# Four modulation steps of a layer moved from TensorE to VectorE in a four-layer model kernel

## The chip, the core and the metric

The kernel runs as one program on one core of a Trainium2 chip. Its engines work side by side: TensorE (PE) multiplies matrices into PSUM, VectorE (DVE) and ScalarE (ACT) work element by element, SyncE (SP) issues the transfers from memory. They meet at semaphores. The metric is the device time of one execution in microseconds (us); lower is better. Everything is in 32-bit floats.

## The reference

A sequence of 256 tokens with 1024 features passes through four layers. The first two are of one block, whose parts are scaled and shifted by a modulation vector that comes from a condition `c` (1 x 1024), a weight `ada_w` (1024 x 6144 for each layer) and a bias:

```python
mod = silu(c) @ ada_w[l] + ada_b[l]          # six vectors of 1024 for layer l
shift, scale, gate, shift2, scale2, gate2 = split(mod, 6)
h = rms_norm(x, norm_mix[l]) * (1 + scale) + shift
x = x + gate * mixer_l(h)                    # l = 0: delta rule and sparse attention; l = 1: gated linear attention
x = x + gate2 * hier_moe(modulate(rms_norm(x, norm_ffn[l]), shift2, scale2))   # 32 experts, 2 per token
```

(In the names of the program; cut from the reference.) The delta rule of layer 0 works in chunks of 64 tokens for four heads of 128. For each chunk it needs the inverse of a unit lower triangular matrix:

```python
tmat = triangular_solve(eye + lmat, eye)     # per chunk and head
w, u = tmat @ (kb * exp(gc)), tmat @ (v * beta)
for each chunk:  v_new = u - w @ state;  o = qg @ state + aqk @ v_new;  state = state * exp(gl) + kd.T @ v_new
```

Layers 3 and 4 are another block with three attentions and another set of experts; the change doesn't touch them.

## The kernel before

**Staging.** All activations stay in on-chip memory with the features (or a chunk's rows) on the 128 partitions. Weights come in blocks of 128 x 4096 words (2 MB) into a ring of six slots; the experts' weights come in parts of 1.5 MB into the same ring and into a few early buffers. SyncE issues the transfers in the order in which the weights are used. A transfer waits until its slot is given back: by TensorE (`unit_done`) or, for blocks that VectorE uses, by VectorE (`mod_ready`). The early buffers of an expert stage are filled when the mixer's output is ready (`mix_ready`). Each engine's order of work is written out by hand; there is no scheduler.

**Modulation.** One step handles 512 of the 6144 columns of `ada_w[l]`, so a layer has 12 steps (`ADA`), the first four of which (`ADA_FIRST`) give shift and scale of the mixer. There are two ways to do a step.

- On TensorE: `pe_ada_rows` (L675) multiplies the eight blocks of 128 rows of the weight with the matching column of silu(c), repeated 32 times, in four column groups of the array (8 products of 32x512). `act_ada_rows` copies the result, `pe_ada_columns` (L684) turns it by four transposes, `act_ada_columns` picks the columns, and `dve_ada` (L739) adds the four groups and the bias later on.
- On VectorE: `dve_mod_sums` (L754) forms the weighted sum of the eight blocks in eight operations, each on 128x512. After eight steps `pe_mod_rows` (L767) sums over the partitions by products with ones, ScalarE copies, `pe_mod_columns` turns, `dve_mod` adds the bias.

Layer 0 does its first four steps on TensorE at the very start and the other eight on VectorE during the mixer's projections. Layer 1 does its last eight on VectorE during its own mixer. Its first four are done on TensorE during layer 0's inverse, long before their use at the end of the first expert stage, where `dve_finish` (L2488) calls `dve_ada`.

**The inverse.** `pe_inverse` (L1498), `dve_inverse` (L1552) and `act_delta_ada` (L1619) hold eight matrices of 128x128 (two tiles of tokens, four heads) and go through levels. At each level TensorE forms eight products for one or two sides (`each`, L1487, or `pe_wide`, L1495), then VectorE adds or copies 128x1024 out of PSUM and ScalarE copies the other side. Between the levels stand the steps `pe_ada`. At the end four sums in place (L1582), half by half, then eight transposes (L1549), then the scan `pe_delta_scan` (L1586) with `dve_delta_scan` (L1642): four chunks, each with a product with the state, a subtraction on VectorE, a product for the new state, and the outputs. Behind it come the output product (`pe_out`, L909) and the experts.

## Time and profile before

| what | value |
|---|---|
| median of 3 runs | 2353.69 us (2351.64 to 2354.48) |
| profiled execution | 2355.05 us, its span 2353.4 us |
| TensorE busy | 2086.1 us (89% of the span) |
| weight loads of TensorE | 1316.5 us (56%) |
| VectorE busy | 705.4 us (30%) |
| ScalarE busy | 426.8 us (18%) |
| memory read | 769.75 MB, mean 328 GB/s |
| mean granted TensorE clock | 0.993 |

The shares are means over stages of different kinds. The chain that ended last is 68% TensorE and 25% transfers, nearly all of the latter the experts' parts. In the rows below a product of 32-bit floats stands as two records, so x16 is eight products. Times are from the start of the span.

### The profile page before, as it was taken

The page shows a single profiled execution, that of the slowest core. Times are in us where ns is not written, and L with a number is a line of the kernel's source. Part 1 is how long each engine was busy: PE and PEld are TensorE (multiplying, and loading weights), DVE is VectorE, ACT ScalarE, POOL GpSimd, SP SyncE. Part 2 cuts the span into 40 slices and gives each one's busy share as a digit, 9 for nine tenths or more (in the row PEclk, how much of TensorE's full clock was granted, in tenths as well). Part 3 has the DMA queues.
Part 4 walks back from the last instruction along what each step waited for, and adds up shares of the span by engine and source line. Part 5 has one row for each costly group of instructions (what it writes and reads, how often), then busy time and mean ns, then how long its engine had stood idle before and what let it go on. Part 6 is the DMA issues. An engine that isn't in the chain of part 4 may idle for free.

```text
span 2353.4 us, 31035 instructions
## 1 busy us (share of the span) xinstructions
PE 2086.1 (89%) x13318; PEld 1316.5 (56%) x13319; DVE 705.4 (30%) x1483; ACT 426.8 (18%) x820; POOL 0.2 (0%) x4
## 2 busy tenths in 40 slices
PE   7998998766768999877676899999999999999997
PEld 4687743323335684332232468886554778885553
DVE  3984321100105722110010244323211643224213
ACT  2242110000001212000000124212211233103111
POOL 0000000000000000000000000000000000000000
PEclk9999999999999999999999999999999999999999
DMA  9755589999999868999999942229999642249996
GB/s 400 300 195 200 240 369 420 425 427 426 427 425 413 361 263 341 423 426 426 427 426 426 425 187 105 79 82 423 424 426 424 264 157 108 107 196 422 425 424 266
DMA packets 69095, 772.53 MB, mean 328 GB/s; under 512 B 7664, under 2 KB 8176, under 8 KB 10608
## 3 DMA queue, kind: packets, MB, share of 16 engines
q1 hardware_dynamic: 68688, 770.57, 79.0%
q8 instruction: 88, 1.44, 0.2%
q10 hardware_dynamic: 288, 0.26, 0.0%
q14 instruction: 31, 0.25, 0.0%
HBM read 769.75 MB, written 1.05 MB: 328 GB/s over the span
## 4 chain that ended last, share of the span: by engine, by line
PE 68%; DMA 25%; DVE 5%; ACT 1%; issue 0%; SPq 0%; ACTq 0%; DVEq 0%
DMA slab<-in_triples 24%; PE psum L577 17%; PE psum L609 12%; PE psum L2303 9%; PE psum L2335 8%; PE psum L2217 5%; PE psum L922 5%; DMA slab<-in_dense 2%; DVE slab L761 2%; PE psum L2231 1%; PE psum L1487 1%; PE psum L2264 1%; PE psum L2243 1%; PE psum L2277 1%; PE psum L975 1%; PE psum L2271 1%
## 5 line engine op out<-in xcount | busy, mean ns | idle before, releaser
L2303 PE MATMUL psum<-slab 128*32 128x512 f32 (+1 forms) x3840 | 458.2, 599 | 206.1 <-DMA slab<-in_triples 194.5
L577 PE MATMUL psum<-slab 128*128 128x128 f32 (+4 forms) x2584 | 463.8, 337 | 1.9 <-ACT slab L3149 1.9
L577 PEld LDWEIGHTS psum<-slab 128*128 128x128 f32 (+2 forms) x2584 | 378.3, 189 | 107.4 <-issue 72.9
L2303 PEld LDWEIGHTS psum<-slab 128*32 128x32 f32 x3840 | 148.4, 110 | 511.5 <-DMA slab<-in_triples 292.0
L609 PE MATMUL psum<-slab 128*128 128x256 f32 x1504 | 332.0, 380 | 1.7 <-DVE slab L2513 0.7
L609 PEld LDWEIGHTS psum<-slab 128*128 128x128 f32 x1504 | 283.4, 189 | 50.0 <-issue 7.2
L2335 PE MATMUL psum<-slab 128*32 128x512 f32 (+1 forms) x1920 | 223.0, 596 | 0.6 <-DMA slab<-in_triples 0.6
L2374 DVE TENSOR_TENSOR slab<-psum,slab 128x512 f32<-128x512 f32 (+1 forms) x44 | 24.6, 558 | 623.9 <-PE psum L2303 478.8
L2217 PE MATMUL psum<-slab 128*128 128x256 f32 x704 | 167.9, 380 | 1.2 <-DVE slab L2378 1.2
L2217 PEld LDWEIGHTS psum<-slab 128*128 128x128 f32 x704 | 126.1, 189 | 20.9 <-issue 5.0
L2344 ACT ACTIVATE slab<-psum,slab 128x128 f32<-128x128 f32 x176 | 66.1, 456 | 315.8 <-PE psum L577 315.8
L2335 PEld LDWEIGHTS psum<-slab 128*32 128x32 f32 x1920 | 53.9, 109 | 117.4 <-issue 110.1
L922 PE MATMUL psum<-slab 128*128 128x256 f32 x512 | 115.1, 381 | 0.0
L2360 ACT ACTIVATE slab<-psum 128x512 f32<-128x512 f32 (+1 forms) x44 | 21.6, 490 | 506.0 <-PE psum L2303 482.9
L922 PEld LDWEIGHTS psum<-slab 128*128 128x128 f32 x512 | 95.8, 189 | 17.0 <-issue 3.7
L2351 DVE TENSOR_SCALAR slab<-psum,slab 128x128 f32<-128x128 f32 x176 | 60.1, 403 | 124.3 <-PE psum L577 124.3
L2378 DVE COPY slab<-psum 128x256 f32<-128x256 f32 x44 | 18.7, 424 | 233.8 <-PE psum L2277 233.8
L761 DVE SCALAR_TENSOR_TENSOR slab<-slab 128x512 f32<-128x512 f32 x112 | 84.2, 752 | 4.0
L3167 DVE TENSOR_TENSOR slab<-psum,slab 128x1024 f32<-128x1024 f32 x16 | 19.6, 1224 | 160.6 <-PE psum L577 160.6
L624 ACT ACTIVATE slab<-psum 128x512 f32<-128x512 f32 (+2 forms) x44 | 24.8, 568 | 216.8 <-PE psum L609 159.2
L2399 DVE COPY slab<-psum 128x512 f32<-128x512 f32 x44 | 30.4, 692 | 102.1 <-PE psum L2335 92.9
L2366 ACT ACTIVATE slab<-psum 128x512 f32<-128x512 f32 x44 | 26.3, 597 | 170.9 <-PE psum L2335 159.4
(443 smaller groups left out, 1440.5 us busy)
## 6 DMA issues: line engine op xcount, KB each, us to landing
slab<-in_triples SPq DMA_DIRECT2D x360, 1536.0 KB, 25.9
slab<-in_dense SPq DMA_DIRECT2D x73, 2048.0 KB, 10.8
slab<-in_pairs SPq DMA_DIRECT2D x14, 2048.0 KB, 8.5
slab<-in_pairs SPq DMA_DIRECT2D x4, 1024.0 KB, 26.5
slab<-in_dense SPq DMA_DIRECT2D x2, 1680.0 KB, 26.1
slab<-in_vec SPq DMA_DIRECT2D x1, 2589.5 KB, 32.8
slab<-in_pairs SPq DMA_DIRECT2D x8, 256.0 KB, 25.5
slab<-in_pairs SPq DMA_DIRECT2D x4, 512.0 KB, 10.0
```

The costliest lines, as they stand in the source:

```text
L577: ins = mm(out_ap, lhs, rhs, start=(n == 0), stop=(n == len(pairs) - 1), skip_group_check=True)
L609: ins = mm(psum[:, b, S * j:S * j + S], narrow(s, width)[:, k, c0 + P * j:c0 + P * j + P], src[:, k, :], start=(k == 0), stop=(k == KD - 1 ...
L624: return A.activation(dst, src, func, **kw).then_inc(sems["lin_read"], 1)
L761: ins = V.scalar_tensor_tensor(out=acc, in0=w[:, k, :], scalar=silc[:, k:k + 1], in1=acc, op0=ALU.mult, op1=ALU.add)
L922: ins = mm(psum[:, b, S * j:S * j + S], sl(w[n // 2], KD)[:, k, c0:c0 + P], src[:, k, :], start=(part is early and j == 0 and k == early[0 ...
L2217: ins = mm(y[:, c, :], ysl[:, P * c:P * c + P], gatedT, start=begin and c % 2 == 0, stop=False, skip_group_check=True)
L2303: ins = mm(psum[WIN * g:WIN * g + WIN, n, :], xg[:, k, WIN * g:WIN * g + WIN], weights_of(w, j, g, extra), start=(k == 0), stop=(k == KD - ...
L2335: ins = mm(psum[WIN * g:WIN * g + WIN, 2 + half, :], hidT[:, f, WIN * g:WIN * g + WIN], weights_of(w, j, g, extra), start=(f == 0), stop=( ...
L2344: ins = A.activation(xg[:, k, :], banks(2, 1, 4, P)[:, k, :], ACT.Identity, scale=gain[:, k:k + 1], bias=shift[:, k:k + 1])
L2351: ins = V.tensor_scalar(xg[:, k, :], banks(3, 1, 4, P)[:, k - 4, :], gain[:, k:k + 1], shift[:, k:k + 1], ALU.mult, ALU.add)
L2366: A.activation(ysl[:, 0:512], psum[:, 2, :], ACT.Copy).then_inc(sems["half_ready"], 1)
L2399: V.tensor_copy(ysl[:, 512:], psum[:, 3, :]).then_inc(sems["results_ready"], 1)
```

## The change

Layer 1's first four modulation steps are done on VectorE. `dve_mod_part` does some of a step's eight operations, and `dve_inverse` calls it between its level operations, 32 operations in eleven places. The weight blocks are the same, in the same order; they are now given back by `mod_ready`. `pe_next_rows` sums the four results over the partitions at the head of `pe_delta_scan`, `act_next_rows` copies, `pe_next_columns` turns them inside the scan behind the outputs of the second chunk, and `dve_next_mod` adds the bias at the end of `dve_delta_scan`. The calls of `pe_ada` in `pe_inverse`, of `act_ada` in `act_delta_ada` and of `dve_ada` in `dve_finish` go. The numbers by which the blocks and units are counted follow.

```diff
+        def dve_mod_part(q, l, j, first, last):
+            if first == 0:
+                q.mod_slot = own_slot(q, "p")
+            w, acc = sl(q.mod_slot, KD), mod_sum(l, j)
+            for k in range(first, last):
+                if k == 0:
+                    ins = V.tensor_scalar(acc, w[:, 0, :], silc[:, 0:1], None, ALU.mult)
+                else:
+                    ins = V.scalar_tensor_tensor(out=acc, in0=w[:, k, :], scalar=silc[:, k:k + 1], in1=acc,
+                                                 op0=ALU.mult, op1=ALU.add)
+                if k < KD - 1:
+                    ins.then_inc(sems["dve_step"], 1)
+                    q.e.wait_ge(sems["dve_step"], q.due("dve_step"))
+                else:
+                    ins.then_inc(sems["mod_ready"], 1)
+
+        def pe_next_rows(q, bank):
+            q.e.wait_ge(sems["mod_ready"], q.due("mod_ready", ADA_FIRST))
+            for g in range(ADA_FIRST):
+                ins = mm(psum[32 * g:32 * g + 32, bank, :], ones[:, 0:32], mod_sum(0, MODS + g), start=True, stop=True,
+                         skip_group_check=True)
+            ins.then_inc(sems["mod_rows"], 1)
...
@@ pe_inverse
             q.e.wait_ge(sems["kv_ready"], q.due("kv_ready"))
-            pe_ada(q, 1, 6)
             q.e.wait_ge(sems["tri_read"], q.due("tri_read"))
...
-            pe_ada(q, 1, 6)
...
-            pe_ada_last(q)
...
-            pe_ada(q, 1, 2)
...
-            pe_ada(q, 1, 2)
@@ dve_inverse
             V.tensor_tensor(Pt, over(ident, TH), Lt, ALU.subtract)
+            dve_mod_part(q, 0, 8, 0, 4)
...
+            dve_mod_part(q, 0, 10, 0, 6)
             q.skip("tri_read", 7)
             for op in (ALU.subtract, ALU.add):
                 for n, half in enumerate(HALVES):
                     q.e.wait_ge(sems["tri_ready"], q.due("tri_ready"))
                     own = kv[:, half[0]:half[-1] + 1, :]
                     V.tensor_tensor(own, own, wide[:, half[0]:half[-1] + 1, :], op).then_inc(sems["tri_read"], 1)
+                    if op == ALU.subtract and n == 0:
+                        dve_mod_part(q, 0, 10, 6, 8)
+                    elif op == ALU.subtract:
+                        dve_mod_part(q, 0, 11, 0, 3)
+                    else:
+                        dve_mod_part(q, 0, 11, 3 + 3 * n, min(6 + 3 * n, KD))
@@ pe_delta_scan
-            pe_ada_last(q)
+            pe_next_rows(q, 2)
             q.e.wait_ge(sems["act_copied"], q.due("act_copied", 2))
...
                 if c > 0:
                     ins.then_inc(sems["scan_out"], 1)
+                if c == 1:
+                    pe_next_columns(q, 3)
                 if c < NCH - 1:
@@ act_delta_ada
-            act_ada(q, 1, 6)
...
+            act_next_rows(q, 2)
@@ dve_delta_scan
             q.skip("state_ready", NCH - 2)
+            dve_next_mod(q, 3)
@@ dve_finish
-                dve_ada(q, 1, ADA_FIRST, 0, 16)
                 dve_coef(q, 0, v("norm_mix1"))
```

TensorE's instructions in the first levels of the inverse, before. L785 turns layer 0's vectors, L1487 and L1495 are the levels' products, L680 and L687 the row products and transposes of a modulation step:

```order
L785 MATMUL psum<-slab 128x4 x8
L1487 MATMUL psum<-slab 128x128 x40
L680 MATMUL psum<-slab 32x512 x8
L1487 MATMUL psum<-slab 128x128 x16
L680 MATMUL psum<-slab 32x512 x8
L687 MATMUL psum<-slab 128x128 x4
L1487 MATMUL psum<-slab 128x128 x8
L687 MATMUL psum<-slab 128x128 x4
L1487 MATMUL psum<-slab 128x128 x16
L1495 MATMUL psum<-slab 128x256 x8
```

And after, where the levels' products are L1530 and L1538 (L828 is the former L785):

```order
L828 MATMUL psum<-slab 128x4 x8
L1530 MATMUL psum<-slab 128x128 x80
L1538 MATMUL psum<-slab 128x256 x8
L1530 MATMUL psum<-slab 128x128 x8
L1538 MATMUL psum<-slab 128x256 x16
```

The levels' products now follow each other with nothing between them.

TensorE's instructions from the last wide products to the first chunks of the scan, before. L1549 are the last transposes, L1600 and L1595 the scan's state products:

```order
L1495 MATMUL psum<-slab 128x256 x8
L680 MATMUL psum<-slab 32x512 x8
L687 MATMUL psum<-slab 128x128 x4
L1549 MATMUL psum<-slab 128x128 x8
L687 MATMUL psum<-slab 128x128 x4
L1600 MATMUL psum<-slab 128x128 x4
L1595 MATMUL psum<-slab 128x128 x4
L1600 MATMUL psum<-slab 128x128 x4
```

And after (L1585 are the last transposes, L776 the new row products, L1649 and L1644 the state products):

```order
L1538 MATMUL psum<-slab 128x256 x16
L1585 MATMUL psum<-slab 128x128 x8
L776 MATMUL psum<-slab 32x512 x4
L1649 MATMUL psum<-slab 128x128 x4
L1644 MATMUL psum<-slab 128x128 x4
L1649 MATMUL psum<-slab 128x128 x4
```

The row products stand ahead of all products of the scan.

VectorE's instructions from the last two copies (L1575, L1576) to the value copy ahead of the scan (L1643), before, with the four sums in place in one row:

```order
L1573 MEMSET slab 64x512
L1575 COPY slab<-psum 128x1024
L1576 COPY slab<-psum 128x1024
L1582 TENSOR_TENSOR slab<-slab,psum 128x1024 x4
L1643 COPY slab<-slab 64x512
```

And after, from the second copy (L1618) to the value copy (L1688); L763 and L765 are the operations of the modulation steps and L1625 the sums:

```order
L1618 COPY slab<-psum 128x1024
L763 TENSOR_SCALAR slab<-slab 128x512
L765 SCALAR_TENSOR_TENSOR slab<-slab 128x512 x5
L1625 TENSOR_TENSOR slab<-slab,psum 128x1024
L765 SCALAR_TENSOR_TENSOR slab<-slab 128x512 x2
L1625 TENSOR_TENSOR slab<-slab,psum 128x1024
L763 TENSOR_SCALAR slab<-slab 128x512
L765 SCALAR_TENSOR_TENSOR slab<-slab 128x512 x2
L1625 TENSOR_TENSOR slab<-slab,psum 128x1024
L765 SCALAR_TENSOR_TENSOR slab<-slab 128x512 x3
L1625 TENSOR_TENSOR slab<-slab,psum 128x1024
L765 SCALAR_TENSOR_TENSOR slab<-slab 128x512 x2
L1688 COPY slab<-slab 64x512
```

Each of the four sums is now followed by two or three operations of a step.

## Rows read from the trace of the kernel before

**Rows 1.** Windows: from and to, length, busy per engine (x instructions), clock, DMA share, GB/s.

```profile
299.00:302.00 3.00, 3.00 (x15) 1.01 (x16) 2.74 (x12) 1.07 (x1) 0.00 (x0) 1.00 0.03 11
380.00:400.00 20.00, 14.09 (x124) 4.53 (x120) 1.71 (x4) 0.69 (x2) 0.00 (x0) 1.00 1.01 426
```

**Rows 2.** Timeline of SyncE: start, length, line, transfer, count.

```profile
172.71 1.28 SPq L399 DMA_DIRECT2D slab<-in_dense  x3
...
202.16 32.29 SPq L399 DMA_DIRECT2D slab<-in_pairs  x4
263.98 1.97 SPq L430 DMA_DIRECT2D slab<-in_triples  x4
...
302.64 117.13 SPq L466 DMA_DIRECT2D slab<-in_triples  x36
```

**Rows 3.** Timeline of TensorE in the inverse and the scan, idle time in brackets.

```profile
180.71 1.93 PE L771 MATMUL psum<-slab 128*32 128x512 f32 x16
...
184.03 1.84 PE L785 MATMUL psum<-slab 128*128 128x4 f32 x16
...
200.17 1.92 PE L680 MATMUL psum<-slab 128*32 128x512 f32 x16
202.03 3.84 PE L1487 MATMUL psum<-slab 128*128 128x128 f32 x32
...
208.14 1.95 PE L1487 MATMUL psum<-slab 128*128 128x128 f32 x16
...
221.16 2.05 PE L1487 MATMUL psum<-slab 128*128 128x128 f32 x16 [2.45 <-DVE slab L1576]
...
226.62 1.92 PE L680 MATMUL psum<-slab 128*32 128x512 f32 x16
...
236.26 1.16 PE L1600 MATMUL psum<-slab 128*128 128x128 f32 x8 [0.30 <-ACT slab L1627]
...
244.64 1.11 PE L1595 MATMUL psum<-slab 128*128 128x128 f32 x8
```

**Rows 4.** Timeline of VectorE in the same stretch.

```profile
193.34 1.22 DVE L1561 COPY slab<-psum 128x1024 f32<-128x1024 f32 x1 [5.51 <-PE psum L1487]
...
200.35 1.23 DVE L1566 COPY slab<-psum 128x1024 f32<-128x1024 f32 x1 [2.58 <-PE psum L1487]
...
205.90 1.23 DVE L1569 TENSOR_TENSOR slab<-psum,slab 128x1024 f32<-128x1024 f32 x1 [3.20 <-PE psum L1487]
210.13 1.22 DVE L1571 TENSOR_TENSOR slab<-psum,slab 128x1024 f32<-128x1024 f32 x1 [3.00 <-PE psum L1487]
...
218.75 1.23 DVE L1575 COPY slab<-psum 128x1024 f32<-128x1024 f32 x1 [5.64 <-PE psum L1495]
219.90 1.21 DVE L1576 COPY slab<-psum 128x1024 f32<-128x1024 f32 x1
224.99 1.22 DVE L1582 TENSOR_TENSOR slab<-slab,psum 128x1024 f32<-128x1024 f32 x1 [3.88 <-PE psum L1495]
...
233.50 0.42 DVE L1643 COPY slab<-slab 64x512 f32<-64x512 f32 x1
...
242.32 1.12 DVE L1657 SCALAR_TENSOR_TENSOR slab<-slab,psum 128x128 f32<-128x128 f32 x4 [2.10 <-PE psum L1600]
```

**Rows 5.** Timeline of VectorE: one whole modulation step in layer 1's mixer.

```profile
757.23 0.48 DVE L758 TENSOR_SCALAR slab<-slab 128x512 f32<-128x512 f32 x1
757.75 5.48 DVE L761 SCALAR_TENSOR_TENSOR slab<-slab 128x512 f32<-128x512 f32 x7
```

**Rows 6.** Windows in the scan, columns as in rows 1; the clock stands behind the engines.

```profile
238.00:240.00 2.00, 1.16 (x8) 0.97 (x8) 0.68 (x2) 0.00 (x0) 0.00 (x0) 1.00 1.00 418
240.00:242.00 2.00, 1.72 (x8) 1.72 (x9) 0.23 (x1) 0.00 (x0) 0.00 (x0) 0.60 0.31 131
242.00:244.00 2.00, 2.00 (x12) 2.00 (x11) 1.12 (x4) 0.00 (x0) 0.00 (x0) 0.55 0.00 0
```

**Rows 7.** Timeline of VectorE at the end of the first expert stage.

```profile
739.43 0.22 DVE L744 TENSOR_REDUCE slab<-slab 128x16 f32<-128x64 f32 x1
739.69 0.17 DVE L746 TENSOR_TENSOR slab<-slab 128x16 f32<-128x16 f32 x1
...
740.27 0.87 DVE L2513 SCALAR_TENSOR_TENSOR slab<-slab,psum 128x256 f32<-128x256 f32 x2 [0.21 <-PE psum L2463]
```

More of the change, by code:

```diff
@@ L351, in build @@
         EVEN_IN_FREE = [2, 5, 7, 9, 11, 13, 15, 17]
-        EVEN_FREE = [18 + j for j in range(ADA_FIRST)] + [23, 25]
-        EVEN_UNITS = 25
+        EVEN_FREE = [19, 21]
+        EVEN_UNITS = 21
         GLA_IN_FREE = [1, 3, 5, 7, 9, 11, 13]
@@ L789, in dve_mod @@
         def dve_mod(q, l, bank):
-            q.skip("ada_columns", ADA_FIRST)
+            if l == 0:
+                q.skip("ada_columns", ADA_FIRST)
             q.e.wait_ge(sems["ada_columns"], q.due("ada_columns"))
@@ L1567, in dve_inverse @@
             V.tensor_tensor(Pt, b42, Pt, ALU.add).then_inc(sems["tri_read"], 1)
+            dve_mod_part(q, 0, 8, 6, 8)
+            dve_mod_part(q, 0, 9, 0, 2)
             q.e.wait_ge(sems["tri_ready"], q.due("tri_ready"))
             V.tensor_tensor(Pt, b42, Pt, ALU.add).then_inc(sems["tri_read"], 1)
+            dve_mod_part(q, 0, 9, 2, 4)
             q.e.wait_ge(sems["tri_ready"], q.due("tri_ready"))
@@ L2000, in dve_gla @@
             q.skip("unit_done", 13)
-            for _ in range(ADA_FIRST + 2):
+            for _ in range(2):
                 pass_slot(q)
```

37 lines of the change are left out of this document (23 added, 14 removed).

## The prediction

> **What bounds the kernel now.** I read the windows first. From 380 us on TensorE is busy only 14.09 of 20 us while the DMA moves 426 GB/s; between 299 and 302 us it is the other way round, with TensorE busy 3.00 of 3 us and a DMA share of 0.03 [rows 1]. The reader is to see an expert stage bound by its weight stream, and ahead of it a point at which the stream stands still: every buffer is full. SyncE's rows say what starts it again: four transfers at 263.98 us, which wait for the mixer's output, and the long run of 36 from 302.64 us, which waits for TensorE's products of the expert pair [rows 2]. So what delays TensorE in the first mixer delays the stream and the end one for one; no later stage is fed from before. The question is what the change does to the start of the delta rule's scan (236.26 us, rows 3) and to its length.
>
> Inside the inverse TensorE and VectorE take turns: each level is a TensorE product, then a VectorE sum or copy. TensorE fills part of its waits with the four modulation steps (L680, 1.92 us each, and the transposes behind them) [rows 3]. VectorE waits 5.51, 2.58, 3.20, 3.00, 5.64 and 3.88 us ahead of its level operations, but its last four sums (L1582, 1.22 us each) all lie between 224.99 and the value copy at 233.50 [rows 4].
>
> **The price of one step on VectorE.** The same operations run for the eight other steps of a layer: a tensor_scalar, 0.52 us from its start to the next, and seven dependent scalar_tensor_tensor in 5.48 us. One lasts 0.75 us, so their pitch is (5.48 - 0.75)/6 = 0.79 us [rows 5]. The Trainium skill (VectorE: DVE Perf Modes, The DRAIN you can't avoid) holds that a semaphore behind each operation costs nothing extra; here the pitch is 0.04 us above the duration, so the trace has a small price for it. By the rule the string priced below would be some 0.5 us shorter.
>
> **First half: 1.3 us gained.** I follow the chain. (a) The first four operations lie in the 5.51 us wait (2.9 us), the next two in the wait of 2.58 us (1.6 us): covered. (b) The L680 at 200.17 goes, so TensorE takes up the next level when VectorE's copy (200.35 + 1.23) ends, at 201.6 instead of 202.03, and is done at 205.5. VectorE carries four parts (2.9 us) from 202.7 to 205.6, so its sum L1569 starts at 205.6, not 205.90. (c) The second L680 and the transposes behind it held TensorE until 208.14, although the sum was ready at 205.90 + 1.23 = 207.13. Without them TensorE goes on at 206.85: 1.3 us earlier. (d) This lead stays through L1571, the products and the two copies, of which the second (L1576) ends at 219.8 instead of 221.1. The two parts behind L1569 (1.6 us of 3.00) and the four behind the memset (3.1 us of 5.64) are covered.
>
> **Second half: VectorE becomes the chain.** Behind L1576 VectorE has, without a rest: six operations 4.45 us, sum 1.22, two 1.57, sum 1.22, three 2.09, sum 1.22, three 2.36, sum 1.22, two 1.57: together 16.9 us. From 219.8 that ends at 236.8; the value copy L1643 that follows stood at 233.50. TensorE needs less than before (the L680 at 226.62 and its like are gone), so it waits: its last four transposes can start only at 235.4, but that no longer decides. What decides is new: the row products stand ahead of the scan and wait for the last part. Behind this wait on TensorE is queued the whole scan. They are four products of 32x512. Eight such took 1.93 us (L771, rows 3), four take 0.95 at the higher clock, so the scan starts at 236.85 + 0.05 + 0.95 = 237.9 instead of 236.26: **+1.6 us**. So of the 1.3 us lead nothing is left, and 1.6 are lost.
>
> **The columns: +0.9 us.** Their four products are put into the scan behind the outputs of the second chunk. There TensorE went straight from the outputs to the next state product at 244.64, while VectorE had had its state ready since 242.32 + 1.12 = 243.44 [rows 3, 4]. TensorE is the later one, so they are added in full: eight of them take 1.84 us (L785, rows 3), four 0.92.
>
> **What costs or gives nothing.** ScalarE loses eight copies and gains one, none of them awaited where it counts. VectorE gains one sum of 16 columns behind its last step of the scan, where it has to wait for TensorE's outputs. At the end of the first expert stage a reduction and a sum of 16 columns go from VectorE; VectorE waited for TensorE's rows behind them (0.21 us ahead of L2513), so this wait becomes longer and nothing is earlier [rows 7]; gone that cover, they are worth 0.4 us. The transfers are the same in the same order. The last of the four weight blocks was issued by 172.71 + 1.28 us with two others, 6 MB in 15 us at 426 GB/s, so they are there by 189; VectorE asks for them at 188, 204, 220 and 228 (the earlier ones were issued earlier) and never waits. The pair blocks that take their slots start at 204, 215, 227 and 237 instead of 202 to 234 [rows 2], and are first used at 299.
>
> **The clock.** At 2.4 GHz the sum is +2.5 us. But the granted clock falls to 1.2 GHz for stretches. One lies in the scan: 0.60 in the window from 240 us, 0.55 in that from 242, so (0.8 + 0.9)/0.5 = 3.4 us at half speed; just ahead TensorE was busy 1.16 of 2 us [rows 6]. TensorE was busy 1.72 and 2.00 of 2 us in it, so it cost about 1.5 us. With the change TensorE has, between 230 and 236.9, only eight transposes to do. I expect the fall there, so that the row products (0.95) and the scan's first four (0.95, L1600) run at half speed: +1.9. The fall inside the scan may then stay (0) or be gone (-1.5). The ends of this term are +0.4 and +1.9; I take +1.0, near the middle, since no row is nearer to one of them. In the first half no fall is expected: the waits there are 1.3 to 1.6 us, and one of 2.45 us (ahead of 221.16, rows 3) brought none.
>
> The Trainium skill (TensorE: Matmul & The Clock Gate, HAM oscillation — how this bites in real kernels) says that the clock falls in a long unbroken wait, and that the work after it starts slow. In this trace TensorE waited no more than 0.85 us at once in the scan ahead of the fall at 240.4, so the trace shows a fall that the rule doesn't cover. By the rule alone the scan's fall is not tied to its short waits, and the change's wait of about 3 us is harmless or costs the 1.9: +2.5 or +4.4 us for the whole. Both lie in the main case below.
>
> **Sum.** +1.6 at the scan's start, +0.9 for the columns, +1.0 for the clock: **+3.5 us**, on the profiled execution's 2355.05 us (span 2353.4). That execution lies 1.4 us above the median of the runs, 2353.69, so I forecast 2353.7 + 3.5 = 2357.2 us.
>
> **The rivals.**
> 1. *The clock turns out well.* The row products run at full speed and the scan's fall is gone: 2.5 - 1.5 = +1.0, between 0 and +2; 2354.7. For it: a low stretch doesn't stand at a fixed place of the code. Against: the long thin stretch just ahead of the row products.
> 2. *Slower for certain.* TensorE's three new waits between 200 and 211 us bring a fall of their own. One such stretch at half speed, 3.4 us, costs up to 1.7; with the slow rows that is 2.5 + 1.9 + 1.7 = +6.1; 2359.8. It decides if the granted clock in 200 to 214 us is below 1. For it: the fillers are what kept TensorE at work there, and the scan's fall came behind waits of 0.85 us. Against: the wait of 2.45 us that did nothing.
> 3. *Faster.* VectorE's parts fit after all, and each sum follows TensorE at once. Then the two pairs of sums end at 226.6 and 230.4 and the scan starts at 231.6 + 0.95 = 232.6 instead of 236.26: -3.7, and with the columns -2.8; 2350.9. It needs the string behind L1576 to be over 5 us shorter than 16.9. Against: the pitch of 0.79 [rows 5], which nothing in the change shortens.
>
> **How the numbers follow.** Main case (+2 to +5) 0.62, rival 1 0.18, rival 2 0.13, rival 3 0.04, something else 0.03. A measurement of this kernel tells about 0.2% from no change, that is 4.7 us. Above +4.7 lie rival 2 and a fifth of the main case: 0.26. Below -4.7 lies almost nothing: 0.03. Within: 0.71. The range reaches from -0.2 to +7.3 us: it takes in rivals 1 and 2 with their spread and leaves out rival 3.
>
> **What would show it.** In the changed profile: 32 operations of the kind of rows 5 between 187 and 237 us with the pitch of 0.79; the second copy ending near 219.8; the four sums starting at about 224.3, 227.1, 230.5 and 234.1; the first scan product near 237.9 (238.8 at the low clock); the column products between the second chunk's outputs and the next state product; the four transfers of 263.98 and the run of 302.64 later by 2.5 to 4.5 us, and so the end. I am wrong if the stream starts later and the end doesn't move, if VectorE waits for a weight block, or if the first half's lead isn't there.

## The result and the profile after

| what | before | after |
|---|---|---|
| median of 5 runs | 2352.98 us (2351.64 to 2354.48) | 2363.54 us (2361.28 to 2367.02) |
| ratio | | 1.0044, 95% interval 1.0033 to 1.0055 |
| profiled execution, its span | 2355.05, 2353.4 us | 2363.72, 2362.0 us |
| TensorE busy | 2086.1 us | 2080.0 us |
| VectorE busy | 705.4 us | 727.5 us |
| mean granted TensorE clock | 0.993 | 0.992 |

The kernel became slower by 10.6 us, where +3.5 was forecast and +7.3 was the end of the range.

VectorE's timeline after the change (start, length, line, operation, count, idle time ahead). L1618 is the second copy (L1576 before), L1625 the four sums, L763 and L765 the moved steps, L1688 the value copy:

```profile
217.31 1.22 DVE L1618 COPY slab<-psum 128x1024 f32<-128x1024 f32 x1
218.44 0.48 DVE L763 TENSOR_SCALAR slab<-slab 128x512 f32<-128x512 f32 x1
218.96 3.90 DVE L765 SCALAR_TENSOR_TENSOR slab<-slab 128x512 f32<-128x512 f32 x5
222.89 1.22 DVE L1625 TENSOR_TENSOR slab<-slab,psum 128x1024 f32<-128x1024 f32 x1
...
225.47 1.22 DVE L1625 TENSOR_TENSOR slab<-slab,psum 128x1024 f32<-128x1024 f32 x1
...
228.69 1.22 DVE L1625 TENSOR_TENSOR slab<-slab,psum 128x1024 f32<-128x1024 f32 x1
...
232.19 1.22 DVE L1625 TENSOR_TENSOR slab<-slab,psum 128x1024 f32<-128x1024 f32 x1
233.32 1.53 DVE L765 SCALAR_TENSOR_TENSOR slab<-slab 128x512 f32<-128x512 f32 x2
234.77 0.41 DVE L1688 COPY slab<-slab 64x512 f32<-64x512 f32 x1
```

Five operations take 3.90 us, a pitch of (3.90 - 0.75)/4 = 0.79, and no row from the second copy to the value copy has idle time: VectorE works from 217.31 to 234.77 without a rest, where it waited 3.88 us ahead of the first sum before [rows 4]. TensorE beside it; L1585 are the last transposes, L776 the row products, L1649 and L1644 products of the scan:

```profile
226.74 2.00 PE L1538 MATMUL psum<-slab 128*128 128x256 f32 x8 [0.52 <-DVE slab L1625]
229.97 0.66 PE L1585 MATMUL psum<-slab 128*128 128x128 f32 x4 [1.22 <-DVE slab L1625]
233.46 0.76 PE L1585 MATMUL psum<-slab 128*128 128x128 f32 x4 [2.83 <-DVE slab L1625]
234.91 1.94 PE L776 MATMUL psum<-slab 128*32 128x512 f32 x8 [0.69 <-DVE slab L765]
236.78 2.08 PE L1649 MATMUL psum<-slab 128*128 128x128 f32 x8
239.71 2.07 PE L1644 MATMUL psum<-slab 128*128 128x128 f32 x8 [0.85 <-DVE slab L1691]
242.63 2.08 PE L1649 MATMUL psum<-slab 128*128 128x128 f32 x8 [0.85 <-DVE slab L1697]
```

The waits of 1.22 and 2.83 us are new, and behind them the products last almost twice as long: four of the scan's took 1.16 us before [rows 3] and take 2.08 here. The windows (columns as in rows 1, the clock behind the engines) show the level:

```profile
232.00:234.00 2.00, 0.54 (x4) 0.42 (x4) 1.97 (x3) 0.00 (x0) 0.00 (x0) 0.97 0.02 8
234.00:236.00 2.00, 1.31 (x10) 0.20 (x8) 1.15 (x3) 0.60 (x1) 0.00 (x0) 0.50 0.41 74
...
238.00:240.00 2.00, 1.15 (x6) 0.85 (x5) 0.69 (x1) 0.00 (x0) 0.00 (x0) 0.50 0.95 401
...
244.00:246.00 2.00, 2.00 (x12) 2.00 (x11) 1.12 (x4) 0.00 (x0) 0.00 (x0) 0.50 0.00 0
246.00:248.00 2.00, 2.00 (x14) 2.00 (x13) 0.00 (x0) 0.00 (x0) 0.00 (x0) 0.62 0.00 0
```

From 233.9 to 247.5 us, 13.7 us long, TensorE has 1.2 GHz; the stretch in rows 6 was 3.4 us long. It covers the row products and the first half of the scan (236.8 to 256.9 us). The stream follows (SyncE's timeline, the rows that answer rows 2; the window ends at 320 us, so the second row counts only what begins ahead of that):

```profile
267.92 2.00 SPq L430 DMA_DIRECT2D slab<-in_triples  x4
...
306.58 10.63 SPq L466 DMA_DIRECT2D slab<-in_triples  x5
```

It starts 3.94 us later at both places (263.98 and 302.64 before). VectorE's first residual sum of the first expert stage, 740.27 in rows 7, stands at 744.28, 4.0 later. In between the delay is smaller: the stream's transfer of 400.8 us starts at 403.1, and up to 689 us they stand 2.3 to 2.8 us later; by 724 us the 4.0 are back. But the end is 8.6 us later. The last weight transfers start at 2284.04 before and at 2289.04 after (+5.0), the output's at 2347.72 and 2356.38 (+8.7). So 3.7 us come in behind that. First TensorE before, then after, at the last group of experts (L2303 and L2349 are the same code); the kernel before has only waits for transfers here, the changed one a wait that the profile names issue, a time in which it shows nothing that TensorE waits for:

```profile
2313.47 1.92 PE L2335 MATMUL psum<-slab 128*32 128x512 f32 x16
2315.22 3.62 PE L2303 MATMUL psum<-slab 128*32 128x512 f32 x32
2320.44 2.01 PE L2303 MATMUL psum<-slab 128*32 128x512 f32 x16 [1.61 <-DMA slab<-in_triples]
```

```profile
2318.47 1.92 PE L2381 MATMUL psum<-slab 128*32 128x512 f32 x16
2325.72 9.09 PE L2349 MATMUL psum<-slab 128*32 128x512 f32 x64 [5.33 <-issue]
```

Not all of the 3.7 us is this wait. The 64 records behind it last 9.09 us, while 32 of the same kind last 3.62 us before: some 1.8 us too many. Here, too, the clock is at its lower level:

```profile
2326.00:2328.00 2.00, 2.00 (x12) 0.85 (x10) 0.00 (x0) 0.00 (x0) 0.00 (x0) 0.50 1.02 430
```

What fills the wait is a branch. Each expert stage has one ahead of its last triple (`pe_over`), so there are four; the view of its line gives their shortest, median and longest duration in ns, before and after:

```profile
L2576 PEldq COMPARE_BRANCH  x4: 344/3144/6232, 687.2 to 2313.9; - x4
L2621 PEldq COMPARE_BRANCH  x4: 334/394/6152, 690.0 to 2318.9; - x4
```

Before, two of the four last some 6 us, in the first two stages, and the last one 0.34; after, only the last one lasts 6.15 us. The waits of the kernel before stand at the same code as in the changed kernel, and waits for transfers come behind them and take them up:

```profile
693.88 7.17 PE L2303 MATMUL psum<-slab 128*32 128x512 f32 x48 [4.91 <-issue]
701.28 2.01 PE L2303 MATMUL psum<-slab 128*32 128x512 f32 x16 [0.22 <-DMA slab<-in_triples]
704.97 2.01 PE L2303 MATMUL psum<-slab 128*32 128x512 f32 x16 [1.69 <-DMA slab<-in_triples]
```

### The profile page after: what moved, and what is told of

It reads as the page before. It is cut to its first block, busy times and chain, and to the rows that moved or that the text cites. A ratio compares the mean times of both kernels' runs of the same rounds, so it can differ in the third digit from the quotient of the medians.

```text
span 2362.0 us, 30935 instructions
## 1 busy us (share of the span) xinstructions
PE 2080.0 (88%) x13254; PEld 1314.6 (56%) x13255; DVE 727.5 (31%) x1514; ACT 424.9 (18%) x813; POOL 0.2 (0%) x4
## 4 chain that ended last, share of the span: by engine, by line
PE 67%; DMA 25%; DVE 6%; ACT 1%; issue 1%; SPq 0%; ACTq 0%; DVEq 0%
DMA slab<-in_triples 23%; PE psum L577 17%; PE psum L609 12%; PE psum L2349 9%; PE psum L2381 8%; PE psum L2263 5%; PE psum L966 5%; DMA slab<-in_dense 2%; DVE slab L804 2%; PE psum L2277 1%; PE psum L2310 1%; PE psum L1530 1%; PE psum L2289 1%; PE psum L2323 1%; PE psum L1019 1%
## 5 line engine op out<-in xcount | busy, mean ns | idle before, releaser
L2349 PE MATMUL psum<-slab 128*32 128x512 f32 (+1 forms) x3840 | 456.6, 597 | 212.2 <-DMA slab<-in_triples 206.8
L2349 PEld LDWEIGHTS psum<-slab 128*32 128x32 f32 x3840 | 147.7, 110 | 516.8 <-DMA slab<-in_triples 307.6
## 6 DMA issues: line engine op xcount, KB each, us to landing
slab<-in_pairs SPq DMA_DIRECT2D x4, 512.0 KB, 10.6
```

The costliest lines, as they stand in the source:

```text
L2349: ins = mm(psum[WIN * g:WIN * g + WIN, n, :], xg[:, k, WIN * g:WIN * g + WIN], weights_of(w, j, g, extra), start=(k == 0), stop=(k == KD - ...
```

## The experiments

The theory that these traces suggest: **K**, the thin work of TensorE ahead of the scan brings the clock down, and that costs most; **C** (later called P), the long branch, that is the wait named issue, depends on where the code lies, since the change takes 129 instructions from TensorE (a 32-bit product counts four, a transpose two). The rival of K is **S**, VectorE's string and the new work ahead of and in the scan cost what they cost at full clock, and the rest is chance.

All ratios are against the kernel before on the same chip. Most kernels were brought to TensorE's instruction count of the kernel before by small products at this place (called padding below):

```diff
+            if m == 0:
+                for _ in range(n):
+                    mm(psum[0:32, 0, 0:4], ident[:, 0:32], ident[:, 0:4], start=True, stop=True, ...)
             pe_over(q.e, m, src, 4 if kind == 1 else 2, q.value("gatedT_ready") + 1,
```

**a_pad**: the changed kernel with 129 such instructions.

> The changed kernel with 32 tiny TensorE products and one more wait put just ahead of the branch of the first expert stage, where TensorE waits for weights anyway: so many instructions (129) as the change took from TensorE's program, so every branch behind stands at its old place again. Theory C (code placement): the changed kernel's wait of 5.3 us (issue) ahead of the last triple of the last expert stage is gone and the same wait is back in the first two expert stages, where it is hidden; 2363.5 - 3.7 = 2359.8 us. Theory K (clock and VectorE's string in the first mixer are all): no change, 2363.5 us.

2361.51 us, ratio 1.0037 (1.0024 to 1.0050). The wait is gone from the last stage and stands in the first two, as in the kernel before; from the last weight transfers' start to the output (the tail, below) it is 63.52 us (63.68 before, 67.34 after). The time hardly moved, where C alone expected 3.7 us less. That the padding has a price of its own is not shown (b_pad256, below, puts it between nothing and 4 us for twice as many instructions).

**b_shift**: the kernel before with 127 instructions more.

> The kernel before with 127 instructions added at the same spot. If the placement acts with a period of 256 instructions, 127 more stand where 129 fewer do: theory C then expects the wait of 5 us in the last expert stage and 2353.0 + 3.7 = 2356.7 us. With another period it could fall anywhere; theory K expects 2353.0 us, within 0.5.

2357.6 us, 1.0020 (1.0009 to 1.0031), slower clear of noise. A wait of 5.4 us stands in the last stage, and the tail is 67.13 us. **b_pad256**, the kernel before with 256 instructions more, tests the period and the padding's price:

> The kernel before with 256 small TensorE instructions (64 products of 32x4) put ahead of the first expert stage; nothing is left out. Theory P (what counts is the position of the code modulo 256 instructions): the waits named issue stand where they do in the kernel before (stages 1 and 2, not in the last), so only the price of the padding shows, and it is an upper bound for what the 129 padding instructions cost in the other kernels: 0 to 2 us, 1.0000 to 1.0009. Rival (the period is not 256 and the shift of 127 hit the last stage by another rule): a wait of about 5 us in another stage, and if it is in the last, 3.5 us more.

2354.9 us, 1.0009 (0.9999 to 1.0018). The waits are where they are before (6.32 and 5.10 us in the first two stages, none in the last), the tail is 63.56 us, and the middle part (from the early transfers to the last ones) 1.85 us longer than before. In the time it can't be told from b_shift either, as the intervals overlap; what tells them apart is the trace: a shift by 256 restores the picture, one by 127 doesn't. That the period is 256 is not shown by one such shift. The pages count what the queue of instructions moved, packets and MB, the first line in the kernel before and the changed one, the second in b_shift and b_pad256:

```profile
q8 instruction: 88, 1.44, 0.2%
q8 instruction: 89, 1.46, 0.2%
```

**a_warm**: fillers whose results nobody uses, in TensorE's waits, and padding to the old count.

```diff
+        def pe_filler(n, bank=3):
+            for _ in range(n):
+                mm(psum[:, bank, 256:512], ident, view(VEC, 256), start=True, stop=True, ...)
@@ pe_inverse
             for half in HALVES:
+                pe_filler(2 if half[0] == 0 else 5)
                 q.e.wait_ge(sems["tri_read"], q.due("tri_read"))
@@ pe_delta_scan
+            pe_filler(1)
             pe_next_rows(q, 2)
...
+                if c > 0:
+                    pe_filler(1, 3 if c < 2 else 2)
                 q.e.wait_ge(sems["vnew_ready"], q.due("vnew_ready"))
...
+                if c == 0:
+                    pe_filler(1)
```

> The changed kernel with twelve products of 128x256 on otherwise idle time of TensorE (2 ahead of the first four transposes, 5 ahead of the other four, 1 ahead of the row products, 4 in the waits of the scan), and placement as before. Theory K: the stretch at half clock of 13.7 us (234 to 247) is gone, so the row products, three state products and the outputs take 4 to 5 us less; the four early transfers start at 263.5 instead of 267.9 us; time 4.5 below a_pad. Rival D (only VectorE's string and the wait for it decide): 0 to 1 us below a_pad, the transfers at 267 us.

2353.08 us, 1.0007 (0.9997 to 1.0017): 7.1 us less than a_pad by the ratios, 8.4 by the medians, from twelve useless products. No stretch of low clock is left in the mixer. K holds. From layer 0's row products to the early transfers it is 80.96 us instead of 86.14, so the trace accounts for 5.2 us, near the 4.5 expected; where the rest of the medians' gain comes from is not shown. Which fillers do it was tried apart. **a_fill_inv** has only the eight ahead of the scan:

> The padded changed kernel with only the eight fillers ahead of the scan: in TensorE's waits before the last transposes and before the row products; none in the scan. Nothing is left out. Theory W (the waits of 1.22 and 2.83 us ahead of the transposes and the thin work between bring the long low stretch): it doesn't start at 233; the row products take 1.06 us instead of 1.94, and at most a stretch of 3.4 us comes inside the scan as in the kernel before. 5 to 7 us under the padded changed kernel (1.0037): 1.0008 to 1.0016. Rival (the scan's own thin work is what brings it down): a low stretch starts a few us later inside the scan, and the gain is under 3 us.

2353.62 us, 1.0003 (0.9993 to 1.0013), as good as all twelve. TensorE's timeline, with L1544 the fillers and L1656 and L1651 the scan:

```profile
227.46 2.32 PE L1544 MATMUL psum<-slab 128*128 128x256 f32 x10
230.45 0.66 PE L1591 MATMUL psum<-slab 128*128 128x128 f32 x4 [0.67 <-DVE slab L1631]
230.94 0.60 PE L1544 MATMUL psum<-slab 128*128 128x256 f32 x2
231.90 1.06 PE L776 MATMUL psum<-slab 128*32 128x512 f32 x8 [0.36 <-DVE slab L765]
232.90 1.16 PE L1656 MATMUL psum<-slab 128*128 128x128 f32 x8
234.91 1.16 PE L1651 MATMUL psum<-slab 128*128 128x128 f32 x8 [0.85 <-DVE slab L1698]
```

The string is as long as in the changed kernel, the row products take 1.06 us instead of 1.94, and the scan keeps its waits of 0.85 us without a fall. **a_fill_scan** has only the four inside the scan:

> The padded changed kernel with only the four fillers inside the scan. Nothing is left out. Theory W: the low stretch starts near 233 as before, but ends sooner, since the scan now has work in its waits; the row products at half speed, 1.0 to 3 us gained of the 7 to 8. Rival: the stretch is as long as before (13.7 us) and the fillers at half speed (1 us each instead of 0.5, in waits of 0.85) make the scan longer: 1.0040 or more.

2355.63 us, 1.0007 (0.9997 to 1.0016). The stretch starts just ahead of the row products, which take 1.93 us, and ends after 6.8 us instead of 13.7.

**none**: how much there is to gain at all, with the four steps left out and the result therefore not the reference's.

> Layer 1's first four modulation steps are left out altogether on every engine (VectorE only gives the blocks back), so layer 1 works with layer 0's vectors; placement as before. It prices what the steps cost in either kernel. By the chain of the rows: the scan starts at 231.7 instead of 236.3 us, the early transfers at 259.4 instead of 264.0, the time is 4.6 us below the kernel before, 2348.4 us. If TensorE's steps were hidden in the kernel before, it is equal to it, 2353.0 us.

2348.11 us, 0.9980 (0.9971 to 0.9989).

**a_short**: the string alone. Each moved step keeps two of its eight operations, so its result is not the reference's either:

```diff
-            for k in range(first, last):
+            for k in [k for k in range(first, last) if k in (0, KD - 1)]:
```

> The changed kernel with 129 small TensorE instructions put ahead of the first expert stage, so that its later code lies where that of the kernel before does, and with only the first and the last of the eight VectorE operations of each of the four moved steps (24 of 32 operations are left out, so layer 1's first vectors are not the reference's). Theory S, VectorE's string sets the scan's start: behind the second copy only 4 of 16 operations are left, so the four sums follow TensorE and the row products start near 229.5 us instead of 234.9, 5.4 us earlier, and the end with them; TensorE's waits get shorter by it, so the long low stretch of the clock should be shorter too, which gives 2 to 4 us more. That is 7 to 9 us under the padded changed kernel, 0.0 to -2 us against the kernel before. Rival, the string is not what decides and only the clock does: the low stretch of 13.7 us from 233 stays, and the time falls by the 5.4 us at most, to 2 us above the kernel before.

2348.93 us, 0.9980 (0.9971 to 0.9989): 13 us under a_pad, more than the 7 to 9 expected. In the traces the row products start at 228.16, a little earlier than the 229.5 of the expectation; the scan begins 6.4 us earlier, and from there to the early transfers it is 26.99 us instead of 31.30. There is no low stretch in the mixer and no filler: the last wait ahead of the row products is 0.88 us instead of 2.83. So the string is the cause of both losses, the late scan and, by the waits that it makes for TensorE, the slow one: a_fill_inv keeps the string and loses only the second.

**a_late**: the string kept, the row and column products moved into TensorE's waits of 0.85 us in the scan.

```diff
@@ pe_delta_scan
-            pe_next_rows(q, 2)
...
+                if c == 2:
+                    pe_next_rows(q, 2)
+                if c == 3:
+                    pe_next_columns(q, 3)
                 q.e.wait_ge(sems["vnew_ready"], q.due("vnew_ready"))
...
-                if c == 1:
-                    pe_next_columns(q, 3)
```

> The padded changed kernel (129 small instructions ahead of the first expert stage), VectorE as in the change, but the row products moved from ahead of the scan into TensorE's wait for the third chunk's difference, and the column products into its wait for the fourth chunk's. Nothing is left out. Theory R (rows and columns each lie in full on the path, 0.95 and 0.92 us at full clock, 1.94 and 1.0 as traced): the scan's first product follows the value copy at 235.2 instead of 236.8, and the columns' 1 us goes: 2 to 3 us under the padded changed kernel, which stood 7.8 us above the kernel before. The long low stretch of the clock should remain, since VectorE's string is as long as before. Rival: the waits of 0.85 us don't cover the products at the low clock (1.9 us), and the gain is under 1.5 us. Another: with more work in the scan's waits the clock comes back sooner and the gain is 4 us or more.

2358.95 us, 1.0018 (1.0008 to 1.0027): 4.5 us under a_pad by the ratios. The scan's first product follows 0.56 us behind the value copy instead of 2.00, and the low stretch is 10.2 us long. Both mechanisms of the expectation are in it. From the second copy to the early transfers the traces differ by 1.9 us (48.84 and 50.76); the rest of the 4.5 is not shown, and the two intervals overlap.

**b_warm**: the kernel before with the four fillers of the scan.

> The kernel before with four filler products (128x256 each, 0.5 us, results unused) in TensorE's waits of the scan: ahead of the first state and in the wait for each chunk's difference. Nothing is left out; 16 instructions are added. Theory K (thin work in the scan brings the clock down): the low stretch at 240.4 us goes, and with it about 1.5 us: 0.9990 to 0.9997 of the kernel before. Rival (the fillers lie partly on the path and the clock falls elsewhere): same or slower by up to 1 us. It also says whether the gain of the fillers in the changed kernel was one that the kernel before could have had too: of 8 us there, at most 1.5 here.

2353.06 us, 0.9997 (0.9988 to 1.0006). The stretch in the scan is gone, and from the scan's first product to the early transfers it is 26.1 us instead of 27.7. In the time this can't be told from nothing.

**a_spread**: the 32 operations dealt out by VectorE's waits, row and column products as in a_late, five fillers, padding to the old count.

```diff
@@ dve_inverse
-            dve_mod_part(q, 0, 8, 0, 4)
+            dve_mod_part(q, 0, 8, 0, 5)
...
-            dve_mod_part(q, 0, 9, 4, 8)
+            dve_mod_part(q, 0, 9, 6, 8)
+            dve_mod_part(q, 0, 10, 0, 5)
...
-            dve_mod_part(q, 0, 10, 0, 6)
+            dve_mod_part(q, 0, 10, 5, 8)
+            dve_mod_part(q, 0, 11, 0, 2)
...
-                    if op == ALU.subtract and n == 0:
-                        dve_mod_part(q, 0, 10, 6, 8)
...
@@ dve_delta_scan, behind the value copy; the last three one by one in the waits for chunks 1 and 2
+            dve_mod_part(q, 0, 11, 2, 5)
```

> Changed kernel, nothing left out, with the 32 VectorE operations dealt out by the waits of the trace: 21 ahead of the second copy (instead of 16), 5 between it and the first sum, none between the sums, 3 behind the value copy and 3 in VectorE's waits of the scan; row products in TensorE's wait for the third chunk's difference, column products in that for the fourth; five filler products for the clock, padded to the instruction count of the kernel before. Theory S + R + K together: the scan's first product near 228 us (232.9 in the changed kernel with fillers, 236.26 before), columns covered, no low stretch in the mixer; 5 us under the changed kernel with fillers, which stood at 1.0007: about 0.9980 (2348 to 2349 us), close to the kernel that leaves these steps out (0.9980). Rival: the operations in the first half push the level sums behind TensorE (0.79 us each where the wait was shorter), and the gain is 2 us or less: 0.9995.

2349.57 us, 0.9979 (0.9970 to 0.9988). It computes the same as the kernel before and is faster than both. The four sums (L1633) now follow TensorE, with the operations behind the value copy:

```profile
222.06 1.22 DVE L1633 TENSOR_TENSOR slab<-slab,psum 128x1024 f32<-128x1024 f32 x1 [2.18 <-PE psum L1538]
223.72 1.22 DVE L1633 TENSOR_TENSOR slab<-slab,psum 128x1024 f32<-128x1024 f32 x1 [0.44 <-PE psum L1538]
225.46 1.22 DVE L1633 TENSOR_TENSOR slab<-slab,psum 128x1024 f32<-128x1024 f32 x1 [0.51 <-PE psum L1538]
227.19 1.22 DVE L1633 TENSOR_TENSOR slab<-slab,psum 128x1024 f32<-128x1024 f32 x1 [0.52 <-PE psum L1538]
...
228.79 2.31 DVE L765 SCALAR_TENSOR_TENSOR slab<-slab 128x512 f32<-128x512 f32 x3
```

In the time nothing is left between it and the kernel that leaves these steps out (0.9980); in the traces that kernel reaches the early transfers 2.8 us sooner (the table below), and a_spread still has a low stretch of 3.4 us, at 217.3. Dealing out, moved products and fillers are not tried apart here. **a_spread_bare** is the same without the padding, so its code lies 20 instructions from the changed kernel's place:

> The kernel with the operations dealt out by the waits and with five fillers, without the padding: its later code lies 20 instructions behind that of the changed kernel, 109 ahead of that of the kernel before. Nothing is left out. Theory P: the place of the last stage's branch is within 20 instructions of where the changed kernel had the wait of 5.3 us; if the wait belongs to a range of places wider than that, it is there again and the time is 3 us above the padded one (2352.5, 0.9993 of before); if the range is narrower, the wait is gone from the last stage, the padding isn't needed, and the time is that of the padded one or 1 us less (0.9975 to 0.9980).

2349.5 us, 0.9983 (0.9973 to 0.9992). The last stage has a wait of 1.92 us named issue, not 5.3, and a tail of 63.5 us: at this place the wait is short enough to vanish in the wait for the transfers. Was that the place? **a_place20** puts the same 20 into the changed kernel, **a_again** is the changed kernel itself beside it:

> The changed kernel with 20 small TensorE instructions (5 products of 32x4) ahead of the first expert stage; nothing is left out. Theory P (the wait belongs to the place of the code): the wait of 5.3 us in the last stage is gone, from the last weight transfers' start to the output it is 63.6 us instead of 67.3, and the time is 3 to 4 us below the changed kernel itself on the same chip, 2359.5 to 2360.5. Rival (the wait belongs to something else that the change brought, and the other kernels lost it through their larger padding or their other work): it stays, and the time is that of the changed kernel.

> The changed kernel itself, as a measure beside a_place20 on the same chip. Both theories: 1.0044 of the kernel before (1.003 to 1.0055), with the wait of 5.3 us in the last stage.

2360.74 us, 1.0036 (1.0021 to 1.0051) against 2361.02 us, 1.0034 (1.0022 to 1.0046): no difference. And the trace of a_again, the same program as the changed kernel, holds a wait of 1.6 us where that one has 5.33:

```profile
2314.08 1.92 PE L2381 MATMUL psum<-slab 128*32 128x512 f32 x16
2317.59 5.48 PE L2349 MATMUL psum<-slab 128*32 128x512 f32 x48 [1.58 <-issue]
2324.58 2.02 PE L2349 MATMUL psum<-slab 128*32 128x512 f32 x16 [1.51 <-DMA slab<-in_triples]
```

The branch ahead of it lasts 2.41 us instead of 6.15. The place alone does not decide, then. The clock of a_again is different too. These are its windows over the row products and the scan's start:

```profile
232.00:234.00 2.00, 1.22 (x8) 0.20 (x8) 1.05 (x2) 0.60 (x1) 0.00 (x0) 0.58 0.57 106
234.00:236.00 2.00, 2.00 (x11) 1.36 (x8) 0.00 (x0) 0.60 (x1) 0.00 (x0) 0.56 0.66 262
236.00:238.00 2.00, 1.15 (x10) 0.96 (x10) 0.69 (x1) 0.00 (x0) 0.00 (x0) 1.00 0.99 426
```

The fall comes at the same operation, but ends after 3.4 us; this execution took 2355.48 us, the fastest of six of this kernel (the others 2360.5 to 2363.9). Three more executions were profiled, two of the changed kernel and one of b_shift:

> The changed kernel itself, one profiled execution. If the wait of 5.3 us belongs to the place of the code, it is there, and from the last weight transfers' start to the output it is 67.3 us; if the place only leads to a wait of 1.6 to 1.9 us, which the transfers hide, and the 5.3 is an exception, it is 63.5 us. The clock's low stretch that starts with the row products: 13.7 us long as in three of four traces, or 3.4 us as in one.

> The same kernel and the same question a second time: 67.3 or 63.5 us from the last weight transfers' start to the output, 13.7 or 3.4 us of low clock.

> The kernel before with 127 small instructions ahead of the first expert stage, as before, one profiled execution. If the place decides: a wait of 5.4 us in the last stage and 67.1 us from the last weight transfers' start to the output; if not, 1.6 to 1.9 us and 63.5 us.

2365.9, 2358.78 and 2360.33 us, one execution each. The wait in the last stage was 5.47, 1.32 and 5.08 us, the branch ahead of it 6.29, 2.15 and 5.91, the tail 67.24, 63.86 and 67.03. So at this place of the code the wait is always there, long in two of four traces of the changed kernel and in both of b_shift, short in the others. In the nine traces at the kernel before's instruction count, its own among them, no such wait of 0.8 us or more stands in the last stage, and its branch takes 0.34 to 0.44 us. The low stretch was 13.7 us long in both new executions of the changed kernel.

## Why the prediction was wrong

I put the traces side by side from one event, the start of the row products of layer 0 (L771 before, L814 after), so that what the clock did earlier drops out:

| us from there to | second copy | scan's first product | early transfers |
|---|---|---|---|
| before | 39.19 | 55.55 | 83.27 |
| b_pad256 | 36.35 | 54.36 | 80.46 |
| after | 36.74 | 56.21 | 87.35 |
| a_pad | 35.38 | 54.84 | 86.14 |
| a_again | 35.37 | 54.84 | 82.34 |
| a_fill_inv | 35.36 | 53.96 | 80.94 |
| a_short | 35.25 | 48.48 | 75.47 |
| a_spread | 36.16 | 50.74 | 77.03 |
| none | 35.26 | 48.17 | 74.27 |

The kernel before without any low stretch is put together from two of them: 36.35 to the second copy (b_pad256), 55.55 - 39.19 = 16.36 from there to the scan (before), and 80.46 - 54.36 = 26.10 from there (b_pad256), 78.81 in all. a_fill_inv is the changed one without: 80.94.

- **First half: right.** 1.3 us of lead forecast; 36.35 - 35.36 = 1.0 at full clock. The working had not read that the trace of before had the lower level here for 6.8 us:

```profile
186.00:192.00 6.00, 5.38 (x25) 5.38 (x26) 1.83 (x3) 1.85 (x8) 0.00 (x0) 0.50 0.51 218
```

- **VectorE's string: right in kind, 0.7 us too long.** 16.9 us forecast from the end of the second copy to the value copy; 234.77 - 218.53 = 16.24 measured. The sums lasted 1.22 us, but the next operation started 1.14 us behind each one's start (222.89 to 224.03); I had added the lengths, which is half of the 0.7. The pitch of 0.79 us held; that a part of it is the semaphore's price, as the prediction has it, is not shown, since no run leaves the semaphores out. So the scan's start is 53.96 - 52.71 = +1.25 at full clock; +1.6 was forecast.
- **The columns: right.** 80.94 - 53.96 = 26.98 against 26.10: +0.9.
- **VectorE never waited for a weight block: right. The delay came out of the first expert stage in full (+4.0): right in its sum,** though inside the stage it was 2.3 to 2.8 us for a long while. That ScalarE's copies and the removed sums cost nothing was not tried apart; nothing is left over for them in the account below.
- **The clock: this is the step that failed.** At full clock the change costs 80.94 - 78.81 = +2.1 us; +2.5 was forecast. For the clock I took +1.0 between ends of 0.4 and 1.9, and the measured term lies beyond the upper end. The place was right: it fell in the thin stretch just ahead of the row products. The length was not. I let one stretch of 3.4 us, the length in rows 6, move a little earlier; what came was a stretch of 13.7 us in the changed kernel's own trace, a_look1, a_look2, a_pad and a_place20, and of 3.4 in a_again only. The trace of after loses (56.21 - 36.74) - (53.96 - 35.36) = 0.9 us in the row products and 31.14 - 26.98 = 4.2 in the scan, 5.0 together; before lost 27.72 - 26.10 = 1.6 there. That is **+3.4 instead of +1.0**. By itself it leaves the sum at 2.1 + 3.4 = +5.5, still inside the range; it takes the next term to leave it. In the first half the trace of before had lost 2.8 us (a stretch of 6.8), that of after 1.4: luck that went the other way in the profile.
- **A term that the sum put at nothing: the branch that shows as a wait named issue.** Counting instructions stood nowhere in the working. The change moves the last stage's code to a place where its branch lasts 2.2 to 6.3 us and TensorE waits 1.3 to 5.5 us, and in the profiled execution it was a long one: 67.34 - 63.68 = +3.7 us, of which some 1.8 are the lower clock behind it. The same waits in the first two stages of the kernel before would have shown that there is such a thing and where it is harmless; no part of the working used them.

Between the two profiled executions the account closes: -0.1 us ahead of the first event, +2.1 at full clock, +3.4 and -1.4 for the clock, +1.0 between the early and the last transfers, +3.7 at the end: 8.7, and 2363.72 - 2355.05 = 8.67. The 1.0 in the middle I can't lay to anything: the same part is 2020.06 us before and 2020.6 to 2022.5 in the four traces of the changed kernel, and it is 2020.7 in b_shift and 2021.9 in b_look, which are one program, so it is no more than the spread. The medians differ by 1.9 us more, as the profiled execution of before was 2.1 above its median. The second measurement of the same pair gave 1.0034 (1.0022 to 1.0046), 8 us; the intervals overlap, and together they reach from 5 to 13 us.

How much of the median the wait named issue makes stays open. It was long in half of four traces, which would be about 1.8 us on average, but a_place20, whose one trace had it short, was no faster than a_again, and a_pad, which has none in the last stage, stood at 1.0037. So for the medians the cause of the excess over the range is in part open. What decides between long and short is open as well.

**The rivals.** The rival "the clock turns out well" forecast 2354.7. a_again's profiled execution came near that number (2355.48) by chance and not on its condition: the row products were slow (1.93 us), most of the scan fast. The one on the slower side looked for a fall between 200 and 214 us; there the clock stayed at its higher level in all four traces of the changed kernel, and the waits of 1.4 us brought nothing. Its size, 2359.8, was nearer to the result than mine, for another reason. "VectorE's parts fit after all" was excluded rightly for the order as it is, and it is what a_spread makes true: its sums follow TensorE at once.

The waits by themselves don't explain the fall. A wait of 2.45 us ahead of a level's products (218.58 after, 221.16 in rows 3), with long unbroken work ahead of it, was followed by a fall in some traces and not in others; waits of 1.22 and 2.83 us with 0.66 us of work between them were followed by one in all eight traces that have them (the changed kernel's four, a_pad, a_place20, a_late and a_fill_scan). The Trainium skill (TensorE: Matmul & The Clock Gate, HAM oscillation — how this bites in real kernels) speaks of one long wait that makes the next work start slow. The rows bear that out in kind, since the work behind is slow, but the length of the loss (5.0 us behind 4.1 us of waiting) could not be had from the wait's length. By the Trainium skill, same page, section "A second HAM failure mode: psum-queue depth-cycling", short idle times between groups of products can keep the clock changing. The rows agree only in that short waits are no protection: in the scan, with waits of 0.85 us, the clock fell in the kernel before, stayed low in a stretch of 13.7 us in the changed one, came back after 3.4 in a_again, and stayed high in a_fill_inv. What sets the length is not shown.

## What to carry to other kernels

Work that is moved out of one engine's waits leaves these waits empty, and the other engine's string makes them longer: add up, for the engine that loses the work, what it still does between the waits, and allow for a clock's loss that covers much of the thin work behind them, not only one stretch of the length last seen. Deal such work out by the waits that the trace shows (5, 3, 4, 2 and 7 operations here, then 5 and the rest behind the value copy), no more ahead of a sum that another engine waits for than VectorE's own wait there holds, and put the products that follow into waits of the consumer. When a change alters the number of TensorE's instructions, go through the whole trace for waits named issue, those hidden behind transfers too, read how long the branches ahead of them last, and profile the same program more than once before a wait of that kind is made part of an explanation.

## What the runs showed of the hardware

- Eight filler products of 0.5 us, their results unused, made the padded changed kernel 8 us faster (1.0037 to 1.0003); 5.2 us of it stand in the traces, between layer 0's row products and the early transfers.
- Low stretches of the clock were 3.4, 6.8, 10.2 or 13.7 us long in the first mixer of these traces, and the same program had 3.4 in one execution and 13.7 in another at the same operation, 5 us of loss against 1.4.
- The same compare-and-branch of an expert stage lasted 0.33 to 0.47 us, 2.2 to 2.7, or 4.5 to 6.3, and the longer ones show as a wait named issue ahead of the first product behind it. Adding 256 instructions left the long ones in their stages (the first two), adding 127 moved the second stage's to the last, and in the changed kernel the last one led to a wait of 1.3 and 1.6 us in two executions and 5.3 and 5.5 in two others.
- A long one in the last stage was followed by the lower clock: in the changed kernel's first trace the 64 records behind it took 9.09 us, some 1.8 us more than at the higher level (3.62 us for 32).
